# Sample attention: keys loaded token-minor, no key transposes, other order of the splits

## What was changed

The host hands over two more arrays, the cached latent and rotary keys with tokens last, and the samples load their keys in that layout; the groups K0 to K6 are gone. The columns of the 16 new tokens come from the middle phase: its transposed keys of the sample tokens are copied to `own`, stored to a scratch and loaded behind the cached columns. Raw keys lie where their low part will be; ScalarE rounds them in three pieces of 1040 columns and VectorE subtracts in place (`NKT` is 3). Within a turn, VectorE takes the maximum and ScalarE the splits of the weights of the sequence before in another order. The values run over the key blocks in `VALUE_ORDER` (0 to 3, the block of new tokens, 4 to 7); the first blocks no longer wait for the last transposed weights (W3 and the groups before it are waited for in two steps). The low parts of the cache rows (the values' operand) go from VectorE to GpSimd for all sequences but the first.

```diff
-KEYS_FROM = 9
-NKT = 7
+KEYS_FROM = 10
+NKT = 3
...
-TURNS = ["W1", "W4", "W2", "W3", "K0", "K1", "K2", "K3", "K4", "K5", "K6", "W0"]
-BEFORE = TURNS[:4]
+TURNS = ["W0", "W1", "W4", "W2", "W3"]
+BEFORE = TURNS[1:]
 NCP = 3
+VALUE_ORDER = (0, 1, 2, 3, PAST // P, 4, 5, 6, 7)
...
+    ct_raw = [raw_at(kept_at + 8 * KPAD, "s_ct_raw0", [2, KPAD]), raw_at(block.middle_at + 8 * KPAD, "s_ct_raw1", [2, KPAD])]
+    kt_raw = [raw_at(kept_at + 20 * KPAD, "s_kt_raw0", [KPAD]), raw_at(block.middle_at + 20 * KPAD, "s_kt_raw1", [KPAD])]
...
+    def load_latent_keys(sp, i, par):
+        raw = latent_raw(i, par)
+        sp.dma_start(raw[:, :, 0:PAST], d["cache_ckv_turned"][bass.ds(i, 1)].rearrange("o p a s -> (o p) a s")).then_inc(ct_loaded[par], 16)
+        sp.dma_start(raw[:, :, PAST:KS], own(i)[:, 0:2]).then_inc(ct_loaded[par], 16)
+
+    def load_rotary_keys(sp, i, par):
         for copy in range(2):
-            sp.dma_start(kr_raw[:, par, 0:KB, copy], row("cache_krope").rearrange("(j p) e -> p j e", p=P)).then_inc(kr_loaded[par], 16)
-            sp.dma_start(kr_raw[0:SLEN, par, KB, copy], row("krope_sample")).then_inc(kr_loaded[par], 16)
+            sp.dma_start(kt_raw[par][copy * RD:(copy + 1) * RD, 0:PAST], d["cache_krope_turned"][bass.ds(i, 1)].rearrange("o e s -> (o e) s")).then_inc(kt_loaded[par], 16)
+        sp.dma_start(kt_raw[par][:, PAST:KS], own(i)[:, 2]).then_inc(kt_loaded[par], 16)
...
     def load_first_keys(sp):
-        load_rotary(sp, 0, 0)
+        load_latent_keys(sp, 0, 0)
+        load_rotary_keys(sp, 0, 0)
 
     def load_second_keys(sp):
-        load(sp, 1, 1)
+        load_cache(sp, 1, 1)
+        load_latent_keys(sp, 1, 1)
...
     @block.sync
     def _(sp):
         def body(i, par):
 
+            sp.wait_ge(S["s_done"], i * 2 - 2)
+            load_latent_keys(sp, i, par)
+            load_rotary_keys(sp, i, par)
             sp.wait_ge(S["cl_ready"], i * NCP - NCP)
-            load(sp, i, par)
-
+            load_cache(sp, i, par)
+
+        sp.wait_ge(heads.S["pv_done"], PAIRS * NG)
+        load_rotary_keys(sp, 1, 1)
...
+        def body(i, par, first, last):                                    # GpSimd
+            if not first:
+                if isinstance(i, int) and i == 1:
+                    pool.wait_ge(S["cl_ready"], NCP)
+                cache_low_pool(pool, i, par, 0)
+            if not first:
+                cache_low_pool(pool, i, par, 1)
+                cache_low_pool(pool, i, par, 2)
...
-            scores(i, par, 0, ["W1", "W4", "W2"])                         # TensorE
-            pe.wait_ge(S["exp_done"], i * 2)
-            scores(i, par, 1, ["W3", "K0", "K1"])
-            values(i - 1, 1 - par, ["K2", "K3", "K4", "K5", "K6", "W0"])
+            scores(i, par, 0, ["W1", "W4", "W2"])
+            pe.wait_ge(S["exp_done"], i * 2)
+            scores(i, par, 1, ["W3", None, None])
+            values(i - 1, 1 - par, "W0")
...
+            if not last:                                                  # ScalarE
+                keys_high(act, i + 1, 1 - par, 0)
+            high("W1", i - 1, 1 - par)
+            if not last:
+                keys_high(act, i + 1, 1 - par, 1)
+            high("W4", i - 1, 1 - par)
+            if not last:
+                keys_high(act, i + 1, 1 - par, 2)
+            high("W2", i - 1, 1 - par)
+            exp(i, 0)
+            high("W3", i - 1, 1 - par)
+            normed(i, 0)
+            if not last:
+                q_high(act, i + 1, 1 - par)
             cache_high(act, i, par, 0)
...
             exp(i, 1)
+            cache_high(act, i, par, 1)
             normed(i, 1)
...
             cache_high(act, i, par, 2)
```

More of the change, by code:

```diff
@@ L1052, in middle_programs @@
     kvg = late.take("m_kvg", [KVL])
+    own = late.take("m_own", [3 * P])
     bank = k.bank
@@ L1075, in middle_programs @@
     kv_stored = [m.sem(f"m_kv_stored{i}") for i in range(2)]
+    own_stored = m.sem("m_own_stored")
     (first_high, first_low, wh_ready, wl_ready, gh_ready, gl_ready, y_done, sum_done, stats_done, mv_done, rstd_step,
@@ L1097, in gates_stored @@
             eng.wait_ge(s, 16 * (HEADS // 2))
+        eng.wait_ge(own_stored, 16)
     k.gates_stored = gates_stored
@@ L1103, in behind_gate @@
         t = j - 3
-        return (t - 1 if 0 <= t - 1 < NPB else None), (t if 0 <= t < NT else None)
+        return (t - 1 if 0 <= t - 1 < NT else None), (t if 0 <= t < NT else None)
     @block.sync
@@ L1161, in _ @@
                     heads.load_table(sp, 1)
+            if j == HEADS - 2:
+                sp.wait_ge(th_k, NT)
+                sp.dma_start(d["scratch_own"], own[:]).then_inc(own_stored, 16)
         store_gate(HEADS - 1)
@@ L1388, in turned_high @@
             act.wait_ge(turned_k, t + 1)
+            if t == NT - 1:
+                nc.scalar.copy(own[:], b[:, 0:3 * P]).then_inc(th_k, 1)
+                return
             round_high(nc, k.ct_h[:, :, cols], b[:, 0:2 * P].rearrange("p (a q) -> p a q", a=2))
@@ L1551, in _ @@
             before, now = behind_gate(j)
-            if before is not None:
+            if before is not None and before < NPB:
                 turned_low_latent(before)
@@ L1566, in bank_free @@
         elif b == 6:
-            pe.wait_ge(c_ready, NT)
+            pe.wait_ge(th_k, NT)
         else:
@@ L1947, in body @@
                     proj(pr + n, s, first and not n)
-                if last and KEYS_FROM <= u < KEYS_FROM + NKT - 1:
-                    k.samples.turn_first(pe, u - KEYS_FROM)
                 if u + 3 < UNITS:
@@ L1957, in body @@
                 proj(pr + 1, "R2", False)
-            else:
-                k.samples.turn_first(pe, NKT - 1)
             values(pr, NG - 1, first)
@@ L2294, in samples_programs @@
     q_h, q_l = early.take("s_q_h", [2, 2, QS], F32R), early.take("s_q_l", [2, 2, QS], F32R)
-    kr_raw = early.take("s_kr_raw", [2, KB + 1, 2, RD])
+    own_raw = early.take("s_own_raw", [2, KS])
+    early.reserve(4 * (2 * (KB + 1) * 2 * RD - 2 * KS))
     c_raw1 = early.take("s_c_raw1", [KB + 1, KVL])
@@ L2315, in samples_programs, with turn_number @@
     names = ("q_loaded uv_loaded zeroed qh_ready ql_ready s_done masked max_done exp_done inv_done p_ready t_done t_high t_out "
-             "o_done o_out ch_ready cl_ready uv_done uv_out og_stored").split()
+             "o_done o_out ch_ready cl_ready kh_ready kl_ready uv_done uv_out og_stored").split()
     S = {n: m.sem("s_" + n) for n in names}
     c_loaded = [m.sem(f"s_c_loaded{i}") for i in range(2)]
[L2319 to L2334, removed]
+    ct_loaded = [m.sem(f"s_ct_loaded{i}") for i in range(2)]
+    kt_loaded = [m.sem(f"s_kt_loaded{i}") for i in range(2)]
+    def turn_number(i, x, par):
+        at = TURNS.index(x)
+        return i * len(TURNS) + at, 6 + (par + at) % 2
     def seqs(eng, body):
@@ L2353, in load_cache, with own, latent_raw @@
         sp.dma_start(c_raw[par][0:SLEN, KB], row("ckv_sample")).then_inc(c_loaded[par], 16)
-    def load_rotary(sp, i, par):
-        row = lambda x: d[x][bass.ds(i, 1)].rearrange("o s e -> (o s) e")
-        for copy in range(2):
-            sp.dma_start(kr_raw[:, par, 0:KB, copy], row("cache_krope").rearrange("(j p) e -> p j e", p=P)).then_inc(kr_loaded[par], 16)
-            sp.dma_start(kr_raw[0:SLEN, par, KB, copy], row("krope_sample")).then_inc(kr_loaded[par], 16)
-    def load(sp, i, par):
-        load_cache(sp, i, par)
-        load_rotary(sp, i, par)
+    def own(i):
+        return d["scratch_own"].rearrange("p (a t) -> p a t", a=3)[:, :, step_columns(i)]
+    def latent_raw(i, par):
+        return own_raw[:] if isinstance(i, int) and i == 1 else ct_raw[par][:, :, 0:KS]
+    def load_latent_keys(sp, i, par):
[3 more added lines that the diff above has]
+    def load_rotary_keys(sp, i, par):
+        for copy in range(2):
+            sp.dma_start(kt_raw[par][copy * RD:(copy + 1) * RD, 0:PAST], d["cache_krope_turned"][bass.ds(i, 1)].rearrange("o e s -> (o e) s")).then_inc(kt_loaded[par], 16)
+        sp.dma_start(kt_raw[par][:, PAST:KS], own(i)[:, 2]).then_inc(kt_loaded[par], 16)
     def load_queries(sp):
@@ L2406, in zero_loads @@
     def zero_loads(pool):
-        for x in (c_raw[0][:, KB], c_raw[1][:, KB], flat(kr_raw[:, 0, KB:KB + 1].rearrange("p o a b -> p o (a b)")), flat(kr_raw[:, 1, KB:KB + 1].rearrange("p o a b -> p o (a b)"))):
+        for x in (c_raw[0][:, KB], c_raw[1][:, KB]):
             nc.gpsimd.memset(x, 0.0).then_inc(S["zeroed"], 1)
@@ L2423, in _ @@
             nc.gpsimd.memset(x.bitcast(F32), 0.0).then_inc(S["zeroed"], 1)
+        def body(i, par, first, last):
[6 more added lines that the diff above has]
+                cache_low_pool(pool, i, par, 2)
+        seqs(pool, body)
     def turn_bank(pe, n, at):
-        if isinstance(n, int) and n < NKT + 2:
+        if isinstance(n, int) and n < 2:
             heads.bank_free(pe, at)
@@ L2431, in turn_bank @@
         return bank[:, at]
[L2433 to L2457, removed]
     @block.tensor
```

(170 more changed lines are left out.)

23 lines of the change are left out of this document (4 added, 19 removed).

## The computation

```python
def latent_attend(q_lat, q_rope, c, kr, w_uv, mask):       # c: (1040, 256), kr: (1040, 64), 16 heads x 16 queries
    s = (jnp.einsum('bqhk,bsk->bhqs', q_lat, c)
         + jnp.einsum('bqhr,bsr->bhqs', q_rope, kr)).astype(jnp.float32) * ATTN_SCALE
    p = jax.nn.softmax(s, axis=-1).astype(c.dtype)
    o_lat = jnp.einsum('bhqs,bsk->bqhk', p, c)
    return jnp.einsum('bqhk,khv->bqhv', o_lat, w_uv)
...
c_all = jnp.concatenate([c_past.astype(c_new.dtype), c_new], axis=1)      # 1024 cached rows + 16 new ones
kr_all = jnp.concatenate([kr_past.astype(kr_new.dtype), kr_new], axis=1)
o = latent_attend(q_lat, q_rope, c_all, kr_all, p['w_uv'], None).reshape(bsz, t, B_WIDTH)
```

## The kernel as it stood

| | |
|---|---|
| time, median of 3 runs | 1937.96 us (1937.92 to 1938.99) |
| profiled execution: its time | 1937.87 us |
| profiled execution: its span | 1935.8 us |
| TensorE busy | 1906.4 us (98%) |
| VectorE busy | 1060.0 us (55%) |
| ScalarE busy | 767.1 us (40%) |
| GpSimd busy | 393.2 us (20%) |
| DMA moved | 158.55 MB, mean 82 GB/s |
| mean granted TensorE clock | 0.998 |

### One profiled run, no edit

One profiled execution on the slowest core, in us unless ns is written; L12 is line 12 of the kernel. 1 busy time (PEld: TensorE's weight loads), 2 busy tenths in 40 slices (PEclk: granted clock), 3 DMA queues, 4 the chain that ended last, 5 costly groups with the idle time before them and its releaser, 6 DMA issues.

```text
span 1935.8 us, 31365 instructions
## 1 busy us (share of the span) xinstructions
PE 1906.4 (98%) x11717; PEld 1801.2 (93%) x11717; DVE 1060.0 (55%) x1934; ACT 767.1 (40%) x1333; POOL 393.2 (20%) x322
## 2 busy tenths in 40 slices
PE   9999999999999999999999999999999999999998
PEld 8999999999988999999999999999999989988886
DVE  4455445545658512422466666676666677653632
ACT  4333233233412221211455555465555567761100
POOL 0222122122311020000043332432433410000000
PEclk9999999999999999999999999999999999999999
DMA  6122022112336312233201111112011253363421
GB/s 195 33 69 68 22 68 79 41 48 68 94 110 197 127 44 70 80 108 104 93 30 50 43 55 58 37 51 66 29 49 42 77 132 99 95 223 136 158 87 44
DMA packets 159458, 158.55 MB, mean 82 GB/s; under 512 B 36144, under 2 KB 140976, under 8 KB 159120
## 3 DMA queue, kind: packets, MB, share of 16 engines
q1 hardware_dynamic: 153472, 138.62, 23.2%
q10 hardware_dynamic: 5728, 18.35, 2.8%
q0 software_dynamic: 176, 0.43, 0.1%
HBM read 115.52 MB, written 41.84 MB: 81 GB/s over the span
## 4 chain that ended last, share of the span: by engine, by line
PE 54%; DVE 7%; issue 5%; ACT 3%; DMA 1%; DVEq 0%; ACTq 0%; SPq 0%
PE ps L115 16%; PE ps L116 16%; PE ps L117 16%; PE ps L1910 1%; PE ps L1893 1%; PE ps L1892 1%; DVE h_pt_l L109 1%; ACT h_p L2027 1%; DVE h_mx L2153 1%; DVE s_mx L2789 1%; DVE h_p L2110 1%; ACT h_p L2016 1%; DVE h_p L2115 1%; DVE h_gate L2175 0%; DMA m_g_raw<-scratch_o 0%
## 5 line engine op out<-in xcount | busy, mean ns | idle before, releaser
L1806 POOL TENSOR_SCALAR h_p<-h_p,h_rsum 128x128 f32<-128x128 f32 (+7 forms) x128 | 221.0, 1728 | 439.4 <-DVE h_rsum L2157 439.4
L115 PE MATMUL ps<-act_h,a_w_l 128*128 128x384 f32 x768 | 271.1, 353 | 3.0 <-DVE act_l L109 3.0
L117 PE MATMUL ps<-act_h,a_w_h 128*128 128x384 f32 x768 | 260.8, 340 | 0.0
L116 PE MATMUL ps<-act_l,a_w_h 128*128 128x384 f32 x768 | 260.6, 339 | 0.0
L115 PE MATMUL ps<-act_h,m_c_l 128*128 128x384 f32 x480 | 162.9, 339 | 0.0
L117 PE MATMUL ps<-act_h,m_c_h 128*128 128x384 f32 x480 | 162.6, 339 | 0.0
L116 PE MATMUL ps<-act_l,m_c_h 128*128 128x384 f32 x480 | 162.5, 339 | 0.0
L115 PEld LDWEIGHTS ps<-act_h,a_w_l 128*128 128x128 f32 x768 | 144.7, 188 | 8.4 <-DVE act_l L109 4.1
L116 PEld LDWEIGHTS ps<-act_l,a_w_h 128*128 128x128 f32 x768 | 144.8, 188 | 3.3 <-issue 3.3
L117 PEld LDWEIGHTS ps<-act_h,a_w_h 128*128 128x128 f32 x768 | 144.7, 188 | 0.0
L104 ACT ACTIVATE h_pt_h<-ps 128x128 fp32r<-128x128 f32 (+2 forms) x192 | 87.1, 490 | 106.6 <-PE ps L1910 106.4
(11 more groups left out here) (320 smaller groups left out, 4796.9 us busy)
## 6 DMA issues: line engine op xcount, KB each, us to landing
a_w_raw<-in_w_in_a SPq DMA_DIRECT2D x31, 512.0 KB, 3.6
m_c_raw<-in_w_in_b SPq DMA_DIRECT2D x20, 512.0 KB, 4.2
scratch_gate<-m_sg SPq DMA_DIRECT2D x16, 576.0 KB, 5.2
o_w_raw<-in_w_out_b SPq DMA_DIRECT2D x16, 512.0 KB, 6.2
h_gate<-scratch_gate SPq DMA_DIRECT2D x62, 128.0 KB, 2.0
scratch_og<-h_gate SPq DMA_DIRECT2D x62, 128.0 KB, 1.7
o_g_raw<-scratch_og SPq DMA_DIRECT2D x24, 256.0 KB, 4.3
scratch_o<-a_sg SPq DMA_DIRECT2D x8, 576.0 KB, 3.2
```

The source lines that it names most:

```text
L115: nc.tensor.matmul(out, ll, rh, start=first, stop=False)
L116: nc.tensor.matmul(out, lh, rl, start=False, stop=False)
L117: return nc.tensor.matmul(out, lh, rh, start=False, stop=last)
L1806: nc.gpsimd.tensor_scalar(weights_of(u), weights_of(u), rsum[:, u % PB], None, ALU.mult).then_inc(S["p_ready"], 1)
```

## Timing with the edit

New time over old: 0.9942, so faster.

The kernel takes 1927.30 us (median of four runs, 1925.98 to 1927.80) against 1938.12 us before (1937.92 to 1938.99): a ratio of 0.9942, interval 0.9925 to 0.9959. It is 10.8 us faster, half of the 22.5 us that were forecast. The profiled execution took 1927.22 us, its span is 1925.4 us.

A forecast was written before the change was run, and what follows sets the result against it. TensorE was taken to set the pace in the samples, so removed work comes off the end: 1937.96 - 23 (transposes) - 3 (waits) + 3.5 (loads) = 1915.5 us, range 1908 to 1923.

The forecast's parts named there:

- The transposes' price: Samples: seven transpose groups removed per sequence, six at 0.43 us and one about 0.3, make 2.9 us; eight sequences 23 us.
- some waits with them: Samples: waits for the splitting of transposed keys, such as 0.25 us ahead of a sequence, go; some 3 us altogether.
- GpSimd's subtractions are hidden: Samples: GpSimd takes three 768-column subtractions, estimated 1.9 us each; the values need them half a turn later, so no cost.
- The first sequence's 2.9 us: Last pair of heads: the first of eight sequences' transpose groups lies there and was counted at 2.9 us like the others.
- The waits for loads: Heads and first turn: ScalarE, in order, may wait for the first two sequences' loads; 3 to 4 us taken off.
- The feared way to a slower kernel: Every turn: late keys hold ScalarE, losing 4 us where 3.3 were gained, about 1943.5 us; slower by over 0.2%: chance 0.03.
- 26 us for transposes and waits: All eight sequences: 23 us for removed transpose groups plus some 3 us for waits on splitting transposed keys.

## Looking back

### Why the prediction was wrong

The direction was right, and what the transposes were worth in a turn; the step that failed is that VectorE's new order of work, and what GpSimd's subtractions hold up, were priced at nothing. The kernel got 10.8 us faster instead of 22.5. The main cause is that new order, in two places: in every turn the second inverse of the row sums now stood behind the split of the next queries, which GpSimd holds up, and in the last turn the split of the first output operand stood ahead of the second maximum. With both orders put right, and everything else of the change kept, the kernel took 1916.7 us instead of 1927.3, 10.6 us less and next to the forecast of 1915.5.

**The transposes' price was right.** The forecast took 2.9 us of key transposes out of each turn, and some waits with them. A turn in the middle of the samples went from 19.70 us to 17.07, and to 16.16 us, all of it TensorE's, where VectorE's order did not hold it. That is 3.5 us a turn for a forecast of about 3.3.

**The last turn was not looked at.** The forecast took each turn as a sum of TensorE's work, and it gave no price to what VectorE now does first. In the last turn the change puts the low part of the first output operand ahead of the second maximum. That operand's high part was ready at about 1692.5 us, the low part at 1694.7, and only then came the maximum of scores that had been finished since about 1691. Exponentials, two cache splits and the first output row's split followed in order, and TensorE waited 4.72 us for that row. Behind the wait its granted clock was 0.66, the six output products stood 0.43 us apart instead of 0.23, and from the first product to the second block of them it took 1.3 us longer than with the clock up. With that one order put back, the wait was 0.25 us, the clock stayed, the stretch from the seventh sequence's values to the second block of output products was 5.7 us shorter, and the kernel took 1920.7 us.

**"GpSimd's subtractions are hidden" was half of the truth.** Their size was right (1.9 us estimated, 1.85 measured), and no wait of TensorE is put down to their results. But the forecast asked only when they are needed, not whom they hold meanwhile. The split of the next queries on VectorE took 1.2 us alone and 4.3 us beside them, the inverse of the row sums stood behind it, ScalarE waited 2.4 us for the inverse, and the weights' splits came late for TensorE: 0.9 us a turn, 4.6 us from the first sequence's values to the seventh's. Two runs show it from two sides. With the subtractions back on VectorE the turns took 16.16 us; with the subtractions left on GpSimd and only the inverse moved ahead of the queries' split, nearly all took the same 16.16 us. The Trainium skill says of this, in "SBUF — State Buffer", section "Who interferes with whom", that a VectorE instruction with two SBUF inputs and a GpSimd instruction that reads SBUF exclude each other for the whole instruction, and that a VectorE instruction with at most one SBUF input, outside the two-port modes, is not held. The trace agrees on both: `s_rq` ended 0.28 us after GpSimd's subtraction and took 2.03 us instead of 0.42, while the maximum, which reads PSUM, overlapped a subtraction for 1.1 us in the last turn with its order put back, and took 1.26 us as ever. It holds the other way too: where VectorE's splits of `o_g` (1.74 us) and `o_w` (1.23 us) came first, two subtractions took 5.64 us instead of 3.7.

**The first sequence's 2.9 us were hardly to be had.** The forecast counted the seven groups in the last pair of heads like the others. TensorE does not set the pace there. With both of VectorE's orders put right, the kernel took 1916.7 us, and with 27 idle transposes put back at the old places as well 1915.5 us. With them the samples began at 1566.35 us; in three profiled executions of other variants without them, whose clock had not fallen either, at 1565.5 to 1566.4, and in the kernel before at 1566.41. So the removal was worth between nothing and 0.9 us there. Without them, TensorE's waits grow (1.76 and 1.93 us, where the kernel before had 0.30 and 1.14), and in some executions the granted clock falls behind them, which costs about 1.5 us more (from the second wait to the first score of the samples it took 11.9 us instead of 10.4). In the kernel after, the clock fell, and the samples began 1.2 us later than before.

**The waits for loads stayed below what was taken off.** The forecast took off 3 to 4 us, as ScalarE might wait for keys in the heads and in the first turn. It waited 0.3 us in the heads and 0.3 and 1.4 us in the first two turns, and behind the last of these TensorE waited 1.5 us. No run takes the loads away, so what they cost TensorE stays open. The feared way to a slower kernel, keys that land late in every turn, did not come about: the cached latent keys land 5.2 us after their issue (median), and ScalarE waited for none behind the second turn. With the orders put right and the turns shorter, it waited 1.2 us in one of them in the profiled execution, and that turn took 0.7 us longer.

**The sum.** Gains by stretches of the profiled executions; of the forecast's 26 us for transposes and waits, one sequence of eight falls to the heads:

| stretch | forecast | measured | both orders put right |
|---|---|---|---|
| up to the samples' first score | 3.25 | -1.19 | -0.87 |
| from there to the seventh sequence's values | 22.75 | 17.51 | 21.29 |
| from there to the second block of output products | 0 | -6.17 | -0.46 |
| behind that | 0 | 0.25 | 0.24 |
| loads, in the first two stretches | -3.5 | not apart | not apart |
| sum, us gained | 22.5 | 10.4 | 20.2 |

The order cost 5.7 us in the last turn and about 4 us in the turns before it, or 4.6 with the one turn that still waited for keys. That the kernel ends next to the forecast once the orders are put right is partly luck: the 3.5 us taken off for ScalarE's waits, of which it showed 2.0, stand against 4.1 us that the heads did not give, where TensorE was not the limit.

### What to carry to other kernels

When work leaves the engine that sets the pace, price the order of the in-order engines next to it: for every operation that is moved ahead, ask what stands behind it and who waits for that, above all in the first and the last turn, which have operations of their own. That the result is needed late does not make work that is moved to GpSimd free; look at what VectorE runs at that time, and put what others wait for ahead of it. And before a removal is counted, look at whether the engine was waiting in that stretch: 2.9 us of work taken from the last pair of heads was worth 0.9 us at most.

### What the runs showed of the hardware

The lower clock of TensorE cost time in two places of a kernel that is 98% busy. Behind one wait of 4.72 us, the granted clock was 0.66 over the next five microseconds, in which it ran part of the time at 1.2 GHz (products of 512 columns 0.43 us apart). It fell to 0.66 behind a wait of 3.58 us too, in the run with the subtractions back on VectorE, and stayed at 1.00 where that wait was 0.25 us. In the heads, behind two waits of 1.76 and 1.93 us with 3.5 us of work between them, it fell in the profiled execution of the kernel after and not in that of the kernel with only the last turn's order put back, whose two waits were the same to 0.01 us. What decided it there stays open.
